# Attention loop: probabilities transposed two items behind the scores instead of three

**Profiler page.** How to read it: one execution, slowest core, us unless ns; L and a number is a source line. 1 busy time by engine, 2 the same in 40 slices (tenths; PEclk the granted TensorE clock), 3 DMA queues, 4 the chain that set the end, 5 groups by cost and what they waited for, 6 DMA issues and landing times.

```text
span 2724.3 us, 42687 instructions
## 1 busy us (share of the span) xinstructions
PE 2658.9 (98%) x16032; PEld 2340.0 (86%) x16032; DVE 1855.1 (68%) x2662; ACT 1400.2 (51%) x1882; POOL 147.9 (5%) x149
## 2 busy tenths in 40 slices
PE   7999999999999999999999999889999999999998
PEld 7999898888888888888888888678888888888887
DVE  4699866677766775677755767756677757765775
ACT  5588755356634553454444544643456535543553
POOL 0001100210000000003100000002200000000003
PEclk9999999999999999999998999789999999999999
DMA  6454335555555555555755665005555555555544
GB/s 210 160 180 146 109 122 168 183 192 185 187 194 190 185 186 192 192 178 174 212 157 171 185 189 171 9 14 185 189 185 188 191 192 186 185 189 193 188 162 147
DMA packets 238535, 464.49 MB, mean 170 GB/s; under 512 B 12506, under 2 KB 14170, under 8 KB 238426
## 3 DMA queue, kind: packets, MB, share of 16 engines
q1 hardware_dynamic: 236922, 460.73, 51.0%
q10 hardware_dynamic: 1504, 2.29, 0.3%
HBM read 460.90 MB, written 2.10 MB: 170 GB/s over the span
## 4 chain that ended last, share of the span: by engine, by line
PE 88%; DVE 4%; DMA 4%; ACT 3%; issue 1%; SPq 0%; DVEq 0%; ACTq 0%
PE bank L1723 47%; PE bank L1726 23%; PE bank L1969 4%; PE bank L1970 4%; PE bank L1971 4%; DVE weight_tail L1083 1%; ACT weight_head L605 1%; PE bank L2005 1%; DMA weight_raw<-in_ffn_w_up 1%; PE bank L2047 1%; DMA w<-in_nsa_cmp_w 1%; DMA weight_raw<-in_cd_w_in 1%; DMA weight_raw<-in_ffn_w_down 1%; ACT prob L1047 1%; PE bank L2084 1%
## 5 line engine op out<-in xcount | busy, mean ns | idle before, releaser
L1083 DVE TENSOR_TENSOR weight_tail<-weight_raw,weight_head 128x2048 fp32r<-128x2048 f32 (+1 forms) x456 | 1000.5, 2195 | 757.2 <-ACT weight_head L605 755.6
L605 ACT ACTIVATE weight_head<-weight_raw 128x2048 fp32r<-128x2048 f32 (+1 forms) x456 | 832.3, 1826 | 969.0 <-DMA weight_raw<-in_ffn_w_up 315.9
L1723 PE MATMUL bank<-norm_in,weight_head 128*128 128x512 f32 x3840 | 1210.8, 397 | 11.4 <-DVE residual L1439 6.7
L1726 PEld LDWEIGHTS bank<-norm_in,weight_tail 128*128 128x128 f32 x3840 | 723.4, 188 | 171.4
L1726 PE MATMUL bank<-norm_in,weight_tail 128*128 128x256 f32 x3840 | 755.9, 278 | 0.0
L1723 PE MATMUL bank<-mixed,weight_head 128*128 128x512 f32 x2176 | 703.6, 398 | 6.7 <-DVE mixed L1500 3.6
L1723 PEld LDWEIGHTS bank<-norm_in,weight_head 128*128 128x128 f32 x3840 | 586.5, 189 | 13.2 <-DVE weight_tail L1083 7.5
L1726 PEld LDWEIGHTS bank<-mixed,weight_tail 128*128 128x128 f32 x2176 | 411.5, 189 | 80.8
L1726 PE MATMUL bank<-mixed,weight_tail 128*128 128x256 f32 x2176 | 463.6, 280 | 0.0
L1723 PEld LDWEIGHTS bank<-mixed,weight_head 128*128 128x128 f32 x2176 | 348.5, 190 | 26.8 <-DVE residual L1439 5.2
L1969 PE MATMUL bank<-norm_in,weight_head 128*128 128x256 f32 x896 | 260.8, 291 | 6.7 <-ACT zx L855 4.4
(11 more groups left out here) (288 smaller groups left out, 1583.1 us busy)
## 6 DMA issues: line engine op xcount, KB each, us to landing
weight_raw<-in_ffn_w_up SPq DMA_DIRECT2D x176, 1024.0 KB, 4.9
weight_raw<-in_ffn_w_down SPq DMA_DIRECT2D x64, 1024.0 KB, 5.0
weight_raw<-in_cd_w_in SPq DMA_DIRECT2D x64, 1024.0 KB, 5.7
weight_raw<-in_ab_w_in SPq DMA_DIRECT2D x56, 1024.0 KB, 4.9
weight_raw<-in_ab_w_out SPq DMA_DIRECT2D x32, 768.0 KB, 4.3
weight_raw<-in_ffn_w_down SPq DMA_DIRECT2D x32, 768.0 KB, 4.2
weight_raw<-in_cd_w_out SPq DMA_DIRECT2D x32, 768.0 KB, 4.2
x_stage<-in_x SPq DMA_DIRECT2D x4, 512.0 KB, 6.0
```

Of the source, the lines that this page charges most:

```text
L605: act.activation(WHEAD[:, off % RING, 0:kt * CW], WRAW[:, off % RING, 0:kt * CW], ACT.Copy)\
L1083: dve.tensor_tensor(WTAIL[:, off % RING, 0:kt * CW], WRAW[:, off % RING, 0:kt * CW], WHEAD[:, off % RING, 0:kt * CW].bitcast(F32), ALU.sub ...
L1723: pe.matmul(bank[c][:, :], head, rhs[:, u * s.kt + k, :], start=u == 0 and k == 0, stop=False)
L1726: mm = pe.matmul(bank[c][:, 0:SEQ], tail, rhs[:, u * s.kt + k, 0:SEQ], start=False, stop=u == s.units - 1 and k == s.kt - 1)
```

**Starting point.**

| what | value |
|---|---|
| median of 3 runs | 2720.64 us |
| profiled execution | 2725.98 us, span 2724.3 us |
| TensorE matmul busy | 2658.9 us (98%) |
| TensorE weight load busy | 2340.0 us (86%) |
| VectorE busy | 1855.1 us (68%) |
| ScalarE busy | 1400.2 us (51%) |
| mean granted TensorE clock | 0.981 of full |
| DMA | 464.49 MB, mean 170 GB/s |

**Task.**

```python
q = rope(q, positions)
k_slc = rope(k_slc, positions)
k_win = rope(k_win, positions)
s_cmp = jnp.einsum("bsged,bngd->bsgen", qg, kc) * scale
...
def masked_softmax(s, mask):
    s = jnp.where(mask, s.astype(jnp.float32), NEG_BIG)
    return jax.nn.softmax(s, axis=-1) * mask
```

**Modification.** The transposes of an item move from three to two iterations behind its scores, the products with the values from four to three, and the copies on ScalarE with them. The probabilities get three buffers instead of four, in another place. The transposed compressed probabilities go to the other PSUM bank of the pair. The finished head is copied out and stored behind the items with t = 0 instead of those with t = 1. The scores of an item with t = 0, which were one matmul over both branches' keys, become two.

```diff
-        PROB = at("prob", places["norm_in"] + 22528, [P, PROBS, 528], F32)
+        PROB = at("prob", places["norm_in"] + 8192, [P, 3, 528], F32)
...
# ScalarE
-            for n in range(last + 6):
+            for n in range(last + 5):
...
-                if 3 <= n < last + 3:
-                    m = n - 3
+                if 2 <= n < last + 2:
+                    m = n - 2
...
-                    act.activation(PTC[0:NCMP, m % 2, :], bank[2 + m % 2][0:NCMP, P:2 * P], ACT.Copy).then_inc(pt_read, 1)
+                    act.activation(PTC[0:NCMP, m % 2, :], bank[3 - m % 2][0:NCMP, P:2 * P], ACT.Copy).then_inc(pt_read, 1)
...
-                if n >= 7 and n % NT == 1:
+                if n >= 6 and n % NT == 0:
                     h = n // NT - 3
                     act.wait_ge(o_done, NT * (h + 1))
...
# VectorE
-            for n in range(items + 6):
+            for n in range(items + 5):
...
-                    if n >= PROBS:
-                        dve.wait_ge(pt_done, n - PROBS + 1)
+                    if n >= 3:
+                        dve.wait_ge(pt_done, n - 2)
...
-                if n >= 7 and n % NT == 1:
+                if n >= 6 and n % NT == 0:
                     h = n // NT - 3
                     dve.wait_ge(o_head, h + 1)
...
# TensorE
-            for n in range(items + 4):
+            for n in range(items + 3):
...
-                    if n >= 4:
-                        pe.wait_ge(pt_read, 2 * (n - 3))
+                    if n >= 3:
+                        pe.wait_ge(pt_read, 2 * (n - 2))
...
-                        pe.matmul(bank[b][:, :].rearrange("p (r k) -> p r k", r=2)[:, :, 0:P], qh, BC[:, 2 * g:2 * g + 2, 0:P],
-                                  start=True, stop=True)
+                        for r in range(2):
+                            pe.matmul(bank[b][:, r * SEQ:r * SEQ + P], qh, BC[:, 2 * g + r, 0:P], start=True, stop=True)
...
-                if 3 <= n < items + 3:
-                    m = n - 3
+                if 2 <= n < items + 2:
+                    m = n - 2
                     b, t = m % 2, m % NT
                     pe.wait_ge(pn_ready, 3 * (m + 1))
-                    pe.wait_ge(s_read, min(m + 3, items))
+                    pe.wait_ge(s_read, min(m + 2, items))
...
-                    pe.transpose(bank[2 + b][0:NCMP, P:2 * P], PROB[:, m % PROBS, 512:512 + NCMP], IDENT[:, :])\
-                      .then_inc(pt_done, 1)
-                if n >= 4:
-                    m = n - 4
+                    pe.transpose(bank[3 - b][0:NCMP, P:2 * P], PROB[:, m % 3, 512:512 + NCMP], IDENT[:, :]).then_inc(pt_done, 1)
+                if n >= 3:
+                    m = n - 3
```

**After the run.** Change in run time: -0.38%.

| | before | after |
|---|---|---|
| median | 2716.98 us (15 runs, 2708.74 to 2725.18) | 2706.95 us (15 runs, 2696.5 to 2710.76) |
| ratio | | 0.9962, 95% interval 0.9949 to 0.9975 |
| profiled execution | 2725.98 us, span 2724.3 us | 2710.76 us, span 2709.0 us |
| mean granted TensorE clock | 0.981 | 0.989 |

The account below looks back on a forecast made before the run. The prediction took the attention loop to be bound by a closed ring of 6.45 us a pair through the finished head's PSUM bank. Pairs +1.5, weight loads +1.5 and drain -3 summed to 0: 2720 us, range 2708 to 2732.

Parts of the forecast that it names:

- the ring that I put in its place: Attention loop after the change: transposes wait for the item scored just before, ScalarE's copy delays exponentials; 6.4 to 6.6 us a pair.
- What bound the loop: Attention loop before: a pair is a closed ring through the finished head's PSUM bank, 6.45 us; TensorE stands 1.13 us.
- that ring at 5.5 us: Hand-over ring in the attention loop, moved behind the 128-key item with exponentials and maxima about 0.7 us shorter: some 5.5 us.
- What binds next: Attention loop: copy ends 0.3 to 0.5 us after the maxima, exponentials, hand-over and VectorE slip; 6.4 to 6.6 us a pair.
- The clock: Half-clock dips in the attention loop: more lost in each, TensorE in both halves; +0.1 us on 16 pairs, +1.5 us.
- The drain: Stretch behind the last item's scores, 14 us at clock 0.62: one iteration less of four, -3 us.
- The two matmuls for one: First-half scores in the attention loop: two more weight loads in each of 16, about 0.1 us each, +1.5 us.
- The strongest case against me: Attention loop: 1.13 us waits and dips vanish, 0.7 us less on 14 pairs, shorter drain, 2707 us; faster had 0.17.
- the second ring: Attention loop with the shorter lag: scores, transposes, ScalarE's copy of factors, next exponentials; 6.4 to 6.6 us a pair.

**Why the prediction of no change was wrong.**

I forecast 2720 us, no change, in 2708 to 2732 us, with faster at 0.17. The time fell from 2716.98 to 2706.95 us, 1 us below the range. The forecast stood on the 2720.64 us of three runs; fifteen gave 2716.98, so 3.7 of the 13 us between forecast and result belong to that base and 10 to the change. The main cause of the 10 us is that TensorE no longer waits for the PSUM bank of a finished head: with that hand-over moved and nothing else, the old kernel took 2707.65 us against 2716.2. The step that failed is the ring that I put in its place. I closed it at 6.4 to 6.6 us a pair, and it is 6.09.

Three words: a dip is a stretch at the lower of the clock's two levels (half clock); the lag is the number of iterations between an item's scores and its transposes; the drain is the stretch between the last item's scores and the first output projection. The steps in turn:

- **What bound the loop: right.** I said that a pair of items was a closed ring through a PSUM bank: a 256-key item's scores, maxima, exponentials, the copy and subtraction of a finished head, and only then the products that reuse its bank. With nothing but this hand-over moved behind the 128-key item, one iteration sooner, the old kernel took 2707.65 us against 2716.2, which is the whole gain of the change. With it left behind the 256-key item but two iterations sooner the old kernel took 2705.25 us. And the new kernel without the moved hand-over, which then falls into the iteration of the products themselves, took 2776.81 us, with TensorE standing 3.57 us a pair for VectorE's subtraction. I also said that moving it would open the ring. It did: TensorE's wait of 1.13 us ahead of the products is gone, and the hand-over ends 0.45 us ahead of them. (I put that ring at 5.5 us from 6.45 less 0.7, which is 5.75; the sum does not use it.)
- **What binds next: mis-sized.** I put the ring of the shorter lag (VectorE's scaling, the transposes, ScalarE's copy, the next exponentials) at 6.4 to 6.6 us a pair, because the copy would end 0.3 to 0.5 us after the maxima and push the exponentials back. In the trace after, the copy ends at 1778.45 us and the maxima at 1778.43: nothing is pushed back, and a pair takes 6.09 us instead of 6.45. The transposes end at 1777.88, while VectorE works on the mask and the maxima of the next item. What does close the ring is VectorE's scaling, which TensorE waits 0.72 us for, and then TensorE's transposes, products and next scores without a gap. From 1780 to 1800 VectorE is busy 17.22 of 20 us.
- **The clock: the wrong sign.** I added 1.5 us for dips that would cost more, because TensorE lay in both halves of the pair. The dips went instead: granted clock 1.00 from 1760 to 1813, where the old kernel had 0.91 in the steady loop and 0.62 in the drain. Over whole executions the median clock rose from 0.986 to 0.990. How much of the 10 us came that way is open, as two estimates disagree. Counted by rows at full clock, 14 pairs shorter by 0.36 us and one iteration less in the drain (1.2 to 1.4 us) make 6.2 to 6.4 us and leave some 4 for the clock. Counted at equal clock, executions with 0.990 took 2708.42 to 2712.99 us before (five, median 2709.47) and 2706.95 to 2710.54 us after (seven, median 2708.66), which leaves 9 for it. And the old kernel with only the hand-over moved behind the 128-key item fell by 8.5 us while its median clock stood at 0.9875 against 0.987. A longer pair alone can bring the clock down: with the hand-over two iterations early and VectorE's iteration made longer, so that a pair took 6.49 instead of 6.03 us, the clock fell from between 0.990 and 0.991 to 0.986 and the time rose by 11.8 us, 5.4 more than 14 pairs of 0.46 us. The Trainium skill, TensorE: Matmul & The Clock Gate, section A second HAM failure mode: psum-queue depth-cycling, describes a matmul kernel in which frequent short idles of TensorE between groups of matmuls make the clock swing between its two levels. By that rule, the trace agrees in kind: the same scores of the old loop took 1.12 us and, behind a wait, 1.95.
- **The drain: too small in the traces.** I took 3 us for one iteration less. It was 6.8 us between the two traces (17.0 to 10.2), of which the one before lies 9 us above its median. The iteration itself is worth 1.2 to 1.4 us: at full clock and with lag three the drain took 11.4 and 11.6 us. The other 5.4 to 5.6 us were half clock and waits of the old drain.
- **The two matmuls for one: nothing.** I took 1.5 us for the extra weight loads. By my own price of 0.1 us for each of two loads in 16 scores it should have been 3.2, and the rows bear that price out: a first half's loads take 0.52 us where they took 0.30. It was not paid all the same. With one matmul put back the new kernel took 2706.9 us against 2706.95, with the same 6.09 us pair. TensorE waits 0.72 us a pair, and the extra loads fit in.
- **The lag of two itself: about nothing.** The old kernel with only the hand-over changed had pairs of 5.88 us (behind the short item) or 6.03 us (two iterations sooner); the new one has 6.09. Over 14 pairs, by my estimate, the shorter lag costs 0.8 to 2.9 us and gives 1.2 to 1.4 back in the drain. The times, 2707.65 and 2705.25 us against 2706.95, cannot be told apart.

The strongest case against me, told in the prediction, was the one that came: the waits gone, the dips with them, 0.7 us less on 14 pairs and a shorter drain, 2707 us. That it met the time so closely is in part luck: the pair became 0.36 us shorter at full clock and 1.0 us shorter as a mean over the last nine pairs of the two traces, and the base was 3.7 us lower. I gave the case too little weight because I had closed the second ring at 6.4 to 6.6 us.

What stays open: which wait or share of idle time makes the clock fall, and how much of the gain is the clock's. The old kernel dipped with one wait of 1.13 us in 6.45; with waits of 1.37 us in 6.49, at another place in the pair, most of the loop of the one trace stayed at full clock, and only the executions' mean clocks show the loss. Also open: the new kernel with its hand-over behind the 256-key item and one iteration sooner took 2710.47 us, 3.5 more than without, with the same 6.09 us pair and a median clock of 0.9885 against 0.990.

**What to carry to other kernels.**

In a software pipeline look for the buffer that is released last, here the PSUM bank of a finished head: give its release one more iteration of room before you change lags or buffer counts, as that alone brought 8.5 us here, and two more brought 11, where the whole change brought 10. Where a lag and a release are moved together, count the iterations from release to reuse again: with the lag shortened and the release left where it was, none was left and the kernel lost 58 us. And do not add up a new ring one operation after the other; lay it over the other engines' rows, since here the copy that I had 0.3 to 0.5 us late ended 0.02 us after the maxima, and the pair took 6.09 us and not 6.5.

**What the runs showed of the hardware.**

- Half-clock time is a large part of a small stall's cost. Pairs 0.46 us longer cost 11.8 us in place of 6.4, and the clock fell with it. Over the 46 executions of the kernel before that ran beside the experiments, 0.001 of mean granted clock went with 2.1 us (a line through them): one at clock 0.980 took 2729.49 us, and one at 0.990 took 2708.42.
- A wait does not always bring half clock: pairs with one wait of 0.92 us (in 6.03) ran at 1.00 from 1740 us to the end of the loop.
- Two matmuls of 128 columns on each branch's keys cost what one with a gap between its halves did: in the new kernel the first half's scores show 0.68 us at full clock as four passes of 128 columns and 0.67 as two of 256, though their weight loads take 0.52 us in place of 0.30.
- An exponential over 256 columns took 0.49 us and one over 128 took 0.39. The Trainium skill, ScalarE: Activation LUTs, section What ACT_TABLE_LOAD costs, gives an activation with a bias from memory as about 280 ns + 0.833 ns a column. By an estimate from that it is 0.493 and 0.387 us, and the trace agrees. So over two branches the short item's exponentials are 0.2 us shorter.
